# A decoder layer on eight cores: weight loads in halves of 64 rows from the first value block on, a shorter load queue, and a new order of the opening

## The chip, the cores and the metric

One Trainium2 chip (trn2), all 8 NeuronCores, one launch. Every core runs the same program on its own inputs. The time is device microseconds of the slowest core.

## What is computed

One layer of a hybrid decoder (batch 1, 512 tokens behind 16 learned meta tokens, model width 1024), float32 in and out. The reference, cut to what matters here:

```python
hn = rms_norm(h, norm_mix_pre)
q_c, kv_c, k_pe, z, xbc, dt_raw = split_cols(hn @ w_in, (384, 256, 64, 1024, 1536, 16))
attn = mla_group(q_c, kv_c, k_pe, ...)        # 8 heads; queries through w_uq, keys and values through w_ukv
ssm = ssd_group(z, xbc, dt_raw, ...)          # causal conv of width 4, silu, chunked scan with 16 heads
mix = concatenate([rms_norm(attn), ssm]) @ w_out                 # 2048 -> 1024
h = h + rms_norm(mix, norm_mix_post)
u = causal_dwconv(rms_norm(h, norm_ffn_pre) @ w_up)              # 1024 -> 5632, width 3
h = h + rms_norm((silu(u[:, :2816]) * u[:, 2816:]) @ w_down, norm_ffn_post)
return h[:, 16:]
```

## The kernel before, in words

**Split of the work.** Core c owns 64 tokens. It computes keys, values and the state-space part for all 528 positions up to its own tokens (they stand in a frame of 528 columns, `TOK`), and queries, gates, output projection and feed-forward part only for a window of 66 columns (`WIN`: its 64 tokens and 2 before them, for the convolution of width 3). Channels lie on the partitions, tokens on the free axis. So every core reads all weights, 118 blocks of up to 128 rows by 4 KB (512 KB), and multiplies each by a narrow window. For the tiles over all 528 columns (`kd`, `kv0`, `kv1`, `B0`, `B1`, `xs0` to `xs7`) input and weights are split into an upper and a lower part and multiplied three times (lines 1211 to 1213, in `tile`).

**The weight stream.** `STREAM` lists the 118 blocks in the order of their use: first the parts of the input projection, then from `uv0` on the value projection (`uv0`, `uv1`), 16 blocks of the output projection (`out8` to `out15`, `out0` to `out7`), 44 up blocks (`up0` to `up43`) and 22 down blocks (`dn0` to `dn21`); `uv0` is number 34, `up0` number 52, `dn21` number 117. SyncE issues all of them, in this order, each by `load(name)`. A load waits for two things: that the block three places ahead in the stream has landed (`QUEUED = 3`, so at most three blocks are under way), and that its place in SBUF is free (`home_at`, a ring of 17 places, later a cycle of some forty that takes in memory of finished stages). Four semaphores `block_landed_0` to `block_landed_3` count the landings in turn, 16 for each load.

**The end of the program.** From `uv0` on nothing but these loads and 128 KB of gains, in two loads of 64 rows, (and the output) moves by DMA, TensorE's instructions aside. TensorE takes up blocks in groups of four (chunk c: `up(c, 0)` to `up(c, 3)`, 16 matmuls of 66 columns a block, line 1219), VectorE and ScalarE make the gated activation, and the down blocks follow three chunks behind (`down`, line 1609, four matmuls of 512 columns a block as the trace counts them). The last seven blocks of the stream are down blocks.

**The opening.** SyncE issues `kd`, the first of the eight k-tiles of x, the vectors, `kv0`, x 1, x 2 and 3, `kv1`, x 4 and 5, x 6 and 7, `B0`, then the tables: the mask, and four tables for the rotary embedding, each a load of 64 rows into one half of the partitions (rows 0 to 63 or 64 to 127). ScalarE makes the upper parts of the weights (`upper`, line 547), the odd upper parts of x (line 558) and the squares of x (line 555); VectorE makes the lower parts of the weights (`lower`, line 816), the even upper parts of x (line 825) and all lower parts of x (line 829), and adds up the squares (lines 850, 852, 854). TensorE fills waits with products of ones (`keep_busy`, line 1228), multiplies k-tile by k-tile as x arrives, and then sums the squares over the partitions (line 1244).

**Two later places.** After the blocks `C0` and `C1` TensorE waits for the sum of the squared queries (`s_qsum`), sums it over partitions (line 1296), and turns eight tiles of the latent keys (line 1200). Between the output projection and the first up block it runs `keep_busy(8, 4)`, while VectorE makes the first of the up blocks' inputs (`x2`, line 1137).

Of the kernel before, what the change touches and what calls it, by code (L numbers as in the profile page):

```python
# [9 lines left out]
ALU = mybir.AluOpType  # L10
# [11 lines left out]
WIN = OWN + HALO  # L22
# [81 lines left out]
QUEUED = 3  # L104
X_CUTS = ((0, 1), (1, 2), (2, 4), (4, 6), (6, 8))
# [40 lines left out]
def layer(nc, x_t, x_win, weights, vectors, skip, gains, cos, sin, rope_win, score_mask, y_t):  # L146
    with ExitStack() as ctx:
# [198 lines left out]
        def landed(name):  # L346
            i = AT[name]
            return s_land[i % (QUEUED + 1)], 16 * (i // (QUEUED + 1) + 1)

# [46 lines left out]
        def _(sp):  # L396
            def load(name):
                i = AT[name]
                h = home_at(i)
                if i >= QUEUED:  # L400
                    sp.wait_ge(*landed(STREAM[i - QUEUED][0]))
                if held(h, i):
                    sp.wait_ge(s_used, held(h, i)[-1] + 1)
                elif h == RING - 1:
                    sp.wait_ge(s_sqadd, 3)
                elif h == NORM_AT:
                    sp.wait_ge(s_kvt, KKV)
                    sp.wait_ge(s_mask, 1)
                elif h == QUERY_AT:
                    sp.wait_ge(*used("uq4"))  # L410
                elif h == LENT_AT:
                    sp.wait_ge(s_cb, 1)
                elif h == LENT_AT + 1:
                    sp.wait_ge(*used("uk1"))
                sp.dma_start(home[h][:, 0:STREAM[i][1]], weights[name]).then_inc(s_land[i % (QUEUED + 1)], 16)

            def load_x(c):
                a, b = X_CUTS[c]
                sp.dma_start(x32[:, a:b, :], x_t[:, a:b, :]).then_inc(s_x[c], 16)
# [5 lines left out]
            load_x(0)  # L425
            sp.dma_start(vec[:, :], vectors).then_inc(s_vec, 16)
            load("kv0")
            load_x(1)
            load_x(2)
            load("kv1")  # L430
# [99 lines left out]
        def _(act):  # L530
# [23 lines left out]
            def squares(k):  # L554
                sc.activation(sqk[:, k, :], x32[:, k, :], ACT.Square).then_inc(s_sq, 1)
# [6 lines left out]
            upper("kd")  # L562
            act.wait_ge(s_x[0], 16)
            squares(0)
            upper("kv0")
# [3 lines left out]
            squares(1)  # L569
            act.wait_ge(s_x[2], 16)  # L570
# [3 lines left out]
            upper("kv1")  # L574
# [227 lines left out]
        def _(dve):  # L802
# [35 lines left out]
            x_parts(1)  # L838
            dve.wait_ge(s_x[2], 16)
            x_parts(2)  # L840
            x_parts(3)
            lower("kv1")
# [7 lines left out]
            ve.tensor_tensor(sqk[:, 0:4, :], sqk[:, 0:4, :], sqk[:, 4:8, :], ALU.add).then_inc(s_sqadd, 1)  # L850
            dve.wait_ge(s_sqadd, 1)
            ve.tensor_tensor(sqk[:, 0:2, :], sqk[:, 0:2, :], sqk[:, 2:4, :], ALU.add).then_inc(s_sqadd, 1)
            dve.wait_ge(s_sqadd, 2)
            ve.tensor_tensor(sqsum[:, :], sqk[:, 0, :], sqk[:, 1, :], ALU.add).then_inc(s_sqadd, 1)
# [3 lines left out]
            dve.wait_ge(s_sqadd, 3)  # L858
# [332 lines left out]
        def _(pe):  # L1191
# [34 lines left out]
            def keep_busy(n, bank):  # L1226
                for _ in range(n):
                    mm(ps[:, bank, 0:P], ones[:, :], ones[:, :], start=True, stop=True)  # L1228
# [5 lines left out]
            for ks in ((1,), (2,), (3,)):  # L1234
                tile("kd", ks, follow=True)
                tile("kv0", ks)
            tile("kv1", FRONT)
            for ks in ((4, 5), (6, 7)):
                tile("kd", ks, follow=True)
                tile("kv0", ks)  # L1240
                tile("kv1", ks)
            pe.wait_ge(s_sqadd, 3)
# [44 lines left out]
            for i in range(2):  # L1287
# [7 lines left out]
            pe.wait_ge(s_qsum, 1)  # L1295
            mm(ps[:, 4, 256:256 + WIN], ones[:, :], qsum[:, :], start=True, stop=True, skip_group_check=True)\
                .then_inc(s_qss, 1)
# [5 lines left out]
            ins.then_inc(s_kvturn, 1)  # L1303

# [286 lines left out]
            keep_busy(8, 4)  # L1591
# [154 lines left out]
```

## Time and profile before

| | us |
|---|---|
| median of 3 runs | 275.79 (275.49 to 277.23) |
| the profiled execution, its own time | 278.09 |
| its span on the slowest core, number 5 | 276.4 |
| spans of the eight cores | 271.6 to 276.4 |
| busy on core 5: TensorE, VectorE, ScalarE | 253.5, 145.6, 90.8 |

All rows below are of core 5 of the profiled execution unless they name another. Times are microseconds from the start of the span. A span is the time from the first to the last instruction; the run's own time holds 1.7 us more. Blocks are 524,288 bytes, so a rate in GB/s turns into a time for each block by division.

### The profile page before, as it was taken

To read this page: it belongs to the slowest core of one execution; us is meant where nothing else is said; L and a number is where in the kernel's file an instruction comes from. 1 tells how busy PE (TensorE), PEld (TensorE's weight loads), DVE (VectorE), ACT (ScalarE), POOL (GpSimd) and SP (SyncE) were. 2 spreads that over 40 slices of the span, in tenths; PEclk is the share of its full clock that TensorE was granted. 3 is DMA by queue.
4 is the path that set the end of the run, shared out by engine and by line. 5 is a ranking of instruction groups with operands and counts; after the bars stand their busy time and mean duration, and the time that the engine had idled before them with its cause. 6 is when DMAs were issued, how large, how long until landed. Compare 5 with 4: busy or idle time off the path is not lost.

```text
span 276.4 us, 9006 instructions; the slowest of 8 cores (271.6 to 276.4 us)
## 1 busy us (share of the span) xinstructions
PE 253.5 (92%) x4017; PEld 227.5 (82%) x4017; DVE 145.6 (53%) x300; ACT 90.8 (33%) x191; POOL 10.7 (4%) x33
## 2 busy tenths in 40 slices
PE   8699999899999799999999998996959899899992
PEld 8599988799989799999877777986949787787860
DVE  2497379982567965875472431020530555545442
ACT  3470451261634433222232334100103333342241
POOL 7122000000000000100000000000000000000000
PEclk9989999999999999999999999999997999999999
DMA  6998999897038987344799777698978898989401
GB/s 153 290 273 258 280 277 255 267 299 232 1 113 299 311 269 263 122 152 154 238 288 302 259 256 263 197 301 263 264 272 266 286 315 310 307 270 285 155 0 38
DMA packets 18704, 64.97 MB, mean 235 GB/s; under 512 B 2208, under 2 KB 2344, under 8 KB 18666
## 3 DMA queue, kind: packets, MB, share of 16 engines
q1 hardware_dynamic: 18586, 64.28, 73.3%
q8 instruction: 31, 0.51, 0.7%
q10 hardware_dynamic: 80, 0.13, 0.1%
q14 instruction: 7, 0.06, 0.1%
HBM read 64.14 MB, written 0.26 MB: 233 GB/s over the span
## 4 chain that ended last, share of the span: by engine, by line
PE 77%; DVE 8%; ACT 5%; issue 5%; DMA 3%; SPq 1%; ACTq 0%; DVEq 0%
PE ps L1219 27%; PE ps L1211 8%; PE ps L1212 7%; PE ps L1213 7%; PE ps L1609 7%; PE ps L1481 4%; PE ps L1452 3%; PE ps L1200 3%; DMA x<-x_t_d 3%; PE ps L1395 3%; DVE conv L896 3%; PE ps L1453 2%; PE ps L1326 1%; PE ps L1228 1%; DVE xpad L878 1%
## 5 line engine op out<-in xcount | busy, mean ns | idle before, releaser
L1211 PE MATMUL ps<-x_hi,weights_hi 128*128 128x264 f32 (+1 forms) x208 | 62.0, 298 | 2.6 <-DVE weights_lo L816 2.2
L1212 PE MATMUL ps<-x_lo,weights_hi 128*128 128x264 f32 (+1 forms) x208 | 59.6, 287 | 0.0
L1219 PEld LDWEIGHTS ps<-x,block 128*64 128x64 f32 x1408 | 47.7, 142 | 14.4 <-issue 13.6
L1213 PE MATMUL ps<-x_hi,weights_lo 128*128 128x264 f32 (+1 forms) x208 | 59.5, 286 | 0.0
L1219 PE MATMUL ps<-x,block 128*64 128x66 f32 x1408 | 48.2, 227 | 6.0 <-issue 5.9
L1211 PEld LDWEIGHTS ps<-x_hi,weights_hi 128*128 128x128 f32 (+1 forms) x208 | 39.1, 188 | 3.8 <-DVE weights_lo L816 2.4
L1212 PEld LDWEIGHTS ps<-x_lo,weights_hi 128*128 128x128 f32 (+1 forms) x208 | 39.1, 188 | 0.1
L1213 PEld LDWEIGHTS ps<-x_hi,weights_lo 128*128 128x128 f32 (+1 forms) x208 | 38.9, 187 | 0.0
L896 DVE SCALAR_TENSOR_TENSOR conv<-xpad,halved_taps,conv 128x528 f32<-128x528 f32 x30 | 23.0, 767 | 5.3 <-ACT conv L621 4.5
L816 DVE TENSOR_TENSOR weights_lo<-block,weights_hi 128x1024 fp32r<-128x1024 f32 (+1 forms) x13 | 16.0, 1229 | 14.9 <-ACT weights_hi L547 14.9
L1609 PE MATMUL ps<-block,act 128*64 128x512 f32 x88 | 22.9, 593 | 0.0
L1159 DVE SCALAR_TENSOR_TENSOR ffn_conv<-up,halved_gate_taps,ffn_conv 128x64 f32<-128x64 f32 x44 | 10.6, 282 | 17.9 <-ACT ffn_conv L779 17.5
L547 ACT ACTIVATE weights_hi<-block 128x1024 fp32r<-128x1024 f32 (+1 forms) x13 | 13.4, 1028 | 13.4 <-DMA block<-w_q_d 7.8
L1219 PE MATMUL ps<-x_window_normed,block 128*64 128x66 f32 (+1 forms) x416 | 14.4, 225 | 0.0
L1219 PEld LDWEIGHTS ps<-x_window_normed,block 128*64 128x64 f32 x416 | 13.0, 137 | 1.5 <-issue 0.7
L1228 PE MATMUL ps<-ones 128*128 128x128 f32 x82 | 12.5, 317 | 1.0 <-POOL stat L482 1.0
L779 ACT ACTIVATE ffn_conv<-up,halved_gate_taps 128x64 f32<-128x64 f32 x22 | 8.6, 436 | 14.2 <-DVE up L1149 14.2
L1481 PE MATMUL ps<-probs_t,kv_tok 128*64 128x106 f32 (+3 forms) x200 | 12.3, 262 | 0.8 <-ACT probs_t L715 0.8
L1228 PEld LDWEIGHTS ps<-ones 128*128 128x128 f32 x82 | 11.8, 230 | 1.1 <-POOL stat L482 1.0
L1481 PEld LDWEIGHTS ps<-probs_t,kv_tok 128*64 128x64 f32 (+1 forms) x200 | 9.4, 135 | 3.8 <-issue 0.9
L621 ACT ACTIVATE conv<-xpad,halved_taps 128x528 f32<-128x528 f32 x8 | 6.7, 832 | 17.3 <-DVE xpad L878 17.1
L878 DVE TENSOR_TENSOR xpad<-ps,rstd_b 128x528 f32<-128x528 f32 x10 | 7.0, 705 | 9.3 <-PE ps L1213 9.3
(232 smaller groups left out, 336.5 us busy)
## 6 DMA issues: line engine op xcount, KB each, us to landing
block<-w_up_d SPq DMA_DIRECT2D x44, 512.0 KB, 5.5
block<-w_dn_d SPq DMA_DIRECT2D x22, 512.0 KB, 5.5
block<-w_out_d SPq DMA_DIRECT2D x16, 512.0 KB, 5.0
block<-w_xs_d SPq DMA_DIRECT2D x8, 512.0 KB, 5.6
block<-w_z_d SPq DMA_DIRECT2D x8, 512.0 KB, 5.4
block<-w_uq_d SPq DMA_DIRECT2D x4, 512.0 KB, 5.9
x<-x_t_d SPq DMA_DIRECT2D x3, 528.0 KB, 12.0
block<-w_q_d SPq DMA_DIRECT2D x4, 384.0 KB, 7.5
```

Of the source, the lines that this page charges most:

```text
L547: sc.activation(whi[part_at(j)][:, 0:w], block_of(name), ACT.Copy).then_inc(s_hi, 1)
L816: ve.tensor_tensor(lower_of(name), block_of(name), whi[part_at(j)][:, 0:STREAM[AT[name]][1]].bitcast(F32), ALU.subtract).then_inc(s_lo, 1)
L878: ve.tensor_tensor(two(xpad[b][:, TAPS - 1:TAPS - 1 + TOK]), pair(PAIR[name]), two(rstd_b[:, :]), ALU.mult)\
L896: ins = ve.scalar_tensor_tensor(conv[b][:, :], xpad[b][:, t:t + TOK], tap(t), conv[b][:, :], ALU.mult, ALU.add)
L1159: ins = ve.scalar_tensor_tensor(cv[b % 2][:, i, :], u32[b % 2][:, i, t:t + OWN], w, cv[b % 2][:, i, :], ALU.mult, ALU.add)
L1211: mm(out, hi[:, w], xhi[:, k, c0:c1], start=k == 0, stop=False)
L1212: mm(out, hi[:, w], xlo[:, k, c0:c1], start=False, stop=False)
L1213: ins = mm(out, lo[:, w], xhi[:, k, c0:c1], start=False, stop=k == KD - 1)
L1219: ins = mm(ps[h * HP:(h + 1) * HP, bank, col0:col0 + n], w[:, h * HP:(h + 1) * HP], moving, start=first, stop=last, skip_group_check=True)
L1228: mm(ps[:, bank, 0:P], ones[:, :], ones[:, :], start=True, stop=True)
L1481: ins = mm(ps[h * HP:(h + 1) * HP, 5, ct * w:(ct + 1) * w], kv_tok[0:k, t, c:c + HP], probs_t[r % 2][0:k, t, 0:w], start=ct == 0 and t == ...
L1609: ins = mm(ps[h * OWN:(h + 1) * OWN, 6, :], act_t[:, j, :], w[:, h * BANK:(h + 1) * BANK], start=j == 0, stop=j == KF - 1)
```

## The change

- From `uv0` on (`IN_HALVES`) each block is loaded by two DMAs: rows 0 to 63 and rows 64 to 127, each of 64 rows by 4 KB. The first waits as before for the landing of the block three places ahead (and for the free place), the second for the landing of the block two places ahead. A landing lets two loads go, the second half of one block and the first half of the next, and 2.5 blocks are under way behind it in place of 3. A block's semaphore counts 32 then.
- Opening: the vectors and `kv0` are issued ahead of x 0; `kv1` ahead of x 2 and 3. ScalarE and VectorE split `kv0` and `kv1` correspondingly early. TensorE takes the first two k-tiles of `kv1` ahead of k-tile 2 of the others, behind three products of ones.
- The squares are added pairwise in four steps in place of three, the first of them once four squares are there.
- The eight turned tiles of the latent keys stand ahead of the sum of the squared queries.
- `keep_busy(8, 4)` ahead of the first up block becomes `keep_busy(6, 4)`.

```diff
+IN_HALVES = AT["uv0"]
...
-            return s_land[i % (QUEUED + 1)], 16 * (i // (QUEUED + 1) + 1)
+            return s_land[i % (QUEUED + 1)], sum(16 if b < IN_HALVES else 32 for b in range(i % (QUEUED + 1), i + 1, QUEUED + 1))
...
-                sp.dma_start(home[h][:, 0:STREAM[i][1]], weights[name]).then_inc(s_land[i % (QUEUED + 1)], 16)
+                if i < IN_HALVES:
+                    sp.dma_start(home[h][:, 0:STREAM[i][1]], weights[name]).then_inc(s_land[i % (QUEUED + 1)], 16)
+                    return
+                for half in range(2):
+                    if half:
+                        sp.wait_ge(*landed(STREAM[i - QUEUED + 1][0]))
+                    r = slice(half * HP, (half + 1) * HP)
+                    sp.dma_start(home[h][r, 0:STREAM[i][1]], weights[name][r, :]).then_inc(s_land[i % (QUEUED + 1)], 16)
...
             load("kd")
-            load_x(0)
             sp.dma_start(vec[:, :], vectors).then_inc(s_vec, 16)
             load("kv0")
+            load_x(0)
             load_x(1)
+            load("kv1")
             load_x(2)
-            load("kv1")
...
+            dve.wait_ge(s_sq, 4)
+            add_squares(1)
...
-            for ks in ((1,), (2,), (3,)):
-                tile("kd", ks, follow=True)
-                tile("kv0", ks)
-            tile("kv1", FRONT)
-            for ks in ((4, 5), (6, 7)):
+            tile("kd", (1,), follow=True)
+            tile("kv0", (1,))
+            keep_busy(3, 7)
+            tile("kv1", (0, 1))
+            for ks in ((2,), (3,), (4, 5), (6, 7)):
                 tile("kd", ks, follow=True)
                 tile("kv0", ks)
                 tile("kv1", ks)
...
-            pe.wait_ge(s_qsum, 1)
-            mm(ps[:, 4, 256:256 + WIN], ones[:, :], qsum[:, :], start=True, stop=True, skip_group_check=True)\
-                .then_inc(s_qss, 1)
             pe.wait_ge(s_kvt, KKV)
...
-            keep_busy(8, 4)
+            keep_busy(6, 4)
```

SyncE's program where the halves begin, `uv0` and the two blocks behind it, in the kernel before (`block_169` to `block_171` are places in SBUF; in brackets what the row waits for, `block_landed_n` being the landings and `block_multiplied` the free place):

```order
L415 DMA block_169<-w_uv_d 128x1024 [waits block_multiplied,block_landed_3]
L415 DMA block_170<-w_out_d 128x1024 [waits block_multiplied,block_landed_0]
L415 DMA block_171<-w_out_d 128x1024 [waits mask_ready,kv_t_ready,block_landed_1]
L415 DMA block_172<-w_out_d 128x1024 [waits block_multiplied,block_landed_2]
L415 DMA block_154<-w_out_d 128x1024 [waits block_multiplied,block_landed_3]
```

The same place now:

```order
L423 DMA block_169<-w_uv_d 64x1024 [waits block_multiplied,block_landed_3]
L423 DMA block_169<-w_uv_d 64x1024 [waits block_landed_0]
L423 DMA block_170<-w_out_d 64x1024 [waits block_multiplied,block_landed_0]
L423 DMA block_170<-w_out_d 64x1024 [waits block_landed_1]
L423 DMA block_171<-w_out_d 64x1024 [waits mask_ready,kv_t_ready,block_landed_1]
L423 DMA block_171<-w_out_d 64x1024 [waits block_landed_2]
```

Each load of 128 rows became two of 64, and the wait for the next landing moved in between them.

SyncE's opening before (`w_kv_d` stands for both `kv0` and `kv1`, `x_t_d` for x; 128x1056 is two k-tiles):

```order
L415 DMA block_154<-w_kd_d 128x640
L419 DMA x_92<-x_t_d 128x528
L426 DMA vec<-vectors_d 128x279
L415 DMA block_155<-w_kv_d 128x1024
L419 DMA x_92<-x_t_d 128x528
L419 DMA x_92<-x_t_d 128x1056
L415 DMA block_156<-w_kv_d 128x1024
L419 DMA x_92<-x_t_d 128x1056 x2
```

And now:

```order
L417 DMA block_154<-w_kd_d 128x640
L433 DMA vec<-vectors_d 128x279
L417 DMA block_155<-w_kv_d 128x1024
L427 DMA x_92<-x_t_d 128x528 x2
L417 DMA block_156<-w_kv_d 128x1024
L427 DMA x_92<-x_t_d 128x1056 x3
```

The first k-tile of x went from second to fourth place, `kv1` from behind the third load of x to ahead of it.

## Rows read from the trace of the kernel before

**Rows 1.** The page, top: span, and busy time of each engine.
```profile
span 276.4 us, 9006 instructions; the slowest of 8 cores (271.6 to 276.4 us)
PE 253.5 (92%) x4017; PEld 227.5 (82%) x4017; DVE 145.6 (53%) x300; ACT 90.8 (33%) x191; POOL 10.7 (4%) x33
```
**Rows 2.** Waits of the DMA queue's own (SyncE): total us, times, longest.
```profile
SPq L415 <- DMA block<-w_up_d: 57.6, 39, 3.6
```
**Rows 3.** Timeline of SyncE: start us, length us, instruction, how many merged.
```profile
135.68 5.63 SPq L415 DMA_DIRECT2D block<-w_up_d  x4
...
243.78 12.28 SPq L415 DMA_DIRECT2D block<-w_dn_d  x7
```
**Rows 4.** The page, DMA issues: count, KB each, median us from issue to landing.
```profile
block<-w_up_d SPq DMA_DIRECT2D x44, 512.0 KB, 5.5
```
**Rows 5.** Timeline of TensorE, the end of the down blocks.
```profile
265.38 5.31 PE L1609 MATMUL ps<-block,act 128*64 128x512 f32 x23
```
**Rows 6.** Busy time by stretch on core 5; last two numbers: DMA share, GB/s.
```profile
17.50:21.50 4.00, 4.00 (x36) 4.00 (x35) 3.96 (x5) 2.38 (x5) 1.98 (x2) 1.00 1.05 226
60.00:65.00 5.00, 5.00 (x96) 4.91 (x92) 3.16 (x5) 0.08 (x2) 0.00 (x0) 1.00 0.99 298
220.00:250.00 30.00, 29.19 (x701) 23.60 (x699) 17.61 (x74) 10.54 (x31) 0.00 (x0) 1.00 0.88 297
```
**Rows 7.** The same stretch, first on core 2, then on core 3.
```profile
17.50:21.50 4.00, 4.00 (x35) 4.00 (x34) 3.96 (x5) 2.64 (x5) 2.40 (x2) 1.00 1.05 204
...
17.50:21.50 4.00, 4.00 (x35) 4.00 (x34) 3.96 (x6) 1.92 (x4) 2.41 (x2) 1.00 1.01 244
```
**Rows 8.** Waits of TensorE from 100 to 262 us, longest group; the page, DMA queue of instructions.
```profile
PE ps L1219 <- issue: 8.4, 6, 3.4
```
```profile
q8 instruction: 31, 0.51, 0.7%
```
**Rows 9.** Timeline of ScalarE and VectorE in the opening.
```profile
9.46 1.06 ACT L547 ACTIVATE weights_hi<-block 128x1024 fp32r<-128x1024 f32 x1 [3.49 <-DMA block<-w_kv_d]
12.75 0.72 ACT L558 ACTIVATE x_hi<-x,vec 128x528 fp32r<-128x528 f32 x1
```
```profile
6.16 0.48 DVE L825 TENSOR_SCALAR x_hi<-x,vec 128x528 fp32r<-128x528 f32 x1
6.68 0.83 DVE L829 SCALAR_TENSOR_TENSOR x_lo<-x,vec,x_hi 128x528 fp32r<-128x528 f32 x1
10.55 1.23 DVE L816 TENSOR_TENSOR weights_lo<-block,weights_hi 128x1024 fp32r<-128x1024 f32 x1 [3.04 <-ACT weights_hi L547]
...
25.24 1.01 DVE L854 TENSOR_TENSOR x_square_sum<-x_square 128x528 f32<-128x528 f32 x1
```
**Rows 10.** Timeline of TensorE in the opening; then its clock by stretch (third number from the end).
```profile
7.77 0.36 PE L1211 MATMUL ps<-x_hi,weights_hi 128*80 128x264 f32 x1
...
11.83 0.39 PE L1211 MATMUL ps<-x_hi,weights_hi 128*128 128x264 f32 x1 [2.19 <-DVE weights_lo L816]
...
30.59 1.06 PE L1244 MATMUL ps<-x_square_sum,ones 128*128 128x176 f32 x6
```
```profile
10.00:15.00 5.00, 2.75 (x14) 2.49 (x15) 3.78 (x5) 3.94 (x7) 0.00 (x0) 0.76 0.98 300
15.00:20.00 5.00, 5.00 (x39) 5.00 (x39) 4.48 (x7) 4.00 (x7) 1.58 (x2) 0.90 1.01 272
```
**Rows 11.** Timeline around the turned keys: TensorE, then ScalarE's last copy of them.
```profile
54.02 0.44 PE L1296 MATMUL ps<-q_square_sum,ones 128*128 128x66 f32 x2 [1.05 <-DVE q_square_sum L938]
...
59.08 1.09 PE L1326 MATMUL ps<-q_normed,block 128*64 128x66 f32 x30
```
```profile
58.61 0.36 ACT L641 ACTIVATE kv_tok<-ps 16x256 f32<-16x256 f32 x1
```
**Rows 12.** Timeline ahead of the first up block: TensorE's filler, VectorE's first input.
```profile
197.23 2.00 PE L1228 MATMUL ps<-ones 128*128 128x128 f32 x16
```
```profile
198.40 0.29 DVE L1137 TENSOR_TENSOR x<-mix_gain_ffn,x_window_ffn 128x132 f32<-128x132 f32 x1
```

More of the change, by code:

```diff
@@ L404, in load @@
                 elif h == RING - 1:
-                    sp.wait_ge(s_sqadd, 3)
+                    sp.wait_ge(s_sqadd, 4)
                 elif h == NORM_AT:
@@ L562, in _ @@
             upper("kd")
+            upper("kv0")
             act.wait_ge(s_x[0], 16)
             squares(0)
-            upper("kv0")
             act.wait_ge(s_vec, 16)
@@ L569, in _ @@
             squares(1)
+            upper("kv1")
             act.wait_ge(s_x[2], 16)
@@ L573, in _ @@
             squares(3)
-            upper("kv1")
             act.wait_ge(s_x[3], 16)
@@ L838, in _ @@
             x_parts(1)
+            lower("kv1")
             dve.wait_ge(s_x[2], 16)
@@ L841, in _, with add_squares @@
             x_parts(3)
-            lower("kv1")
+            def add_squares(n):
+                ve.tensor_tensor(sqk[:, 0:2, :], sqk[:, 0:2, :], sqk[:, 2 * n:2 * n + 2, :], ALU.add).then_inc(s_sqadd, 1)
+            dve.wait_ge(s_sq, 4)
+            add_squares(1)
             dve.wait_ge(s_x[3], 16)
@@ L849, in _ @@
             dve.wait_ge(s_sq, KD)
-            ve.tensor_tensor(sqk[:, 0:4, :], sqk[:, 0:4, :], sqk[:, 4:8, :], ALU.add).then_inc(s_sqadd, 1)
             dve.wait_ge(s_sqadd, 1)
-            ve.tensor_tensor(sqk[:, 0:2, :], sqk[:, 0:2, :], sqk[:, 2:4, :], ALU.add).then_inc(s_sqadd, 1)
+            add_squares(2)
             dve.wait_ge(s_sqadd, 2)
+            add_squares(3)
+            dve.wait_ge(s_sqadd, 3)
             ve.tensor_tensor(sqsum[:, :], sqk[:, 0, :], sqk[:, 1, :], ALU.add).then_inc(s_sqadd, 1)
@@ L857, in _ @@
             dve.wait_ge(s_rstd, 1)
-            dve.wait_ge(s_sqadd, 3)
+            dve.wait_ge(s_sqadd, 4)
             dve.wait_ge(s_xw, 1)
@@ L1241, in _ @@
                 tile("kv1", ks)
-            pe.wait_ge(s_sqadd, 3)
+            pe.wait_ge(s_sqadd, 4)
             for i in range(3):
@@ L1303, in _ @@
             ins.then_inc(s_kvturn, 1)
+            pe.wait_ge(s_qsum, 1)
+            mm(ps[:, 4, 256:256 + WIN], ones[:, :], qsum[:, :], start=True, stop=True, skip_group_check=True)\
+                .then_inc(s_qss, 1)
             tile("xs0", FRONT)
```

## The prediction

> **What bounds the kernel now.** I read the page first: TensorE is busy for 253.5 us of a span of 276.4 us, every other engine for little over half of it or less [rows 1]. So the kernel is bound by TensorE as long as its weights are there. Whether they are is a question of the load stream, and so the DMA queue's own waits come second: from the up blocks on SyncE waits again and again for landings, 39 times for an up block alone, 57.6 us together [rows 2]. The stream thus runs at the pace of the DMA engines; the places in SBUF hold it up seldom. Third, the timelines of SyncE and of TensorE's end show how far the stream is ahead. Seven down loads are issued from 243.78 us on, the last of them 12.28 - 0.33 us later, at 255.7 us [rows 3]. A load takes 5.5 us to land [rows 4], so the last block is there at 261.2 us. TensorE's last run of down products ends at 265.38 + 5.31 = 270.7 us, and the last block's four take the last 0.9 us of it (23 in 5.31 us), so it is needed at 269.8 us [rows 5]. The whole lead at the end is 8.6 us. The stream is continuous from the fourth up block, number 55, which SyncE issues at 135.7 us [rows 3], to number 117 at 255.7 us: 62 blocks in 120.0 us, 1.94 us each. It could take 62 blocks at (120.0 + 8.6) / 62 = 2.07 us each, 253 GB/s, before TensorE waited for it. That is the number on which this change hangs.
>
> **The change, part by part. The halves.** Both halves of a block carry the same bytes in the same 4 KB rows as before, so the only questions are how fast loads of 64 rows go, and what the shorter queue does. The trace has a stretch with such loads: the rotary tables, four loads of 64 rows to one half of the partitions, beside a mask of 66 rows and blocks of 128 rows. From 17.5 to 21.5 us the DMA engines are busy without a break (share 1.05) and move 226 GB/s [rows 6]. With 128-row loads alone a share of 0.99 gives 298 GB/s, and the steady stream 297 GB/s at a share of 0.88 [rows 6]. The engines are thus as busy or busier on 64-row loads and move a quarter less; HBM can't be the reason, since the rate is lower than the one that it gives at other times. On other cores the same stretch gives 204 GB/s (core 2, the lowest of eight) and 244 GB/s (core 3, the highest) [rows 7]. The bounds for the halves are therefore 204 GB/s (2.57 us a block) on one side and, on the other, the rate of today with its 1.94 us a block, if half-height loads in a long run don't get into each other's way. I take 235 GB/s, between core 5's 226 and the highest of the eight: the tables have rows of 2 KB, half as long, and so twice the share of whatever each row costs. 524,288 bytes at 235 GB/s are 2.23 us.
>
> The Trainium skill has a rule that speaks against the change. Its page "SBUF — State Buffer", section "Door 1: The DMA port swizzle", says that partitions 0 to 63 reach only 8 of the 16 DMA ports, and gives 196 GB/s for 64 partitions against 328 for 128; the section on two DMAs to both halves adds that they gain 6% over one. By that rule, the trace agrees in direction: 226 against 298 GB/s. The page's figures would give an estimate of 208 GB/s, 2.52 us a block, and a last block 27 us late.
>
> The sum for the stream: 62 blocks at 2.23 us are 138.3 us, so the last block is issued at 135.7 + 138.3 = 274.0 us and lands 5.5 us later at 279.5 us; it was needed at 269.8 us. That is +9.7 us. What waits then is TensorE's queue, on `block_landed`, with the down products and the whole end behind it; nothing on VectorE or ScalarE can hide that. The blocks from `uv0` to `out7` have the same slower pace but are loaded long ahead of use, and the stream is empty for a while before `up0`; they cost nothing.
>
> The shorter queue by itself: behind each landing 2.5 blocks are under way in place of 3. If a load went on taking 5.5 us to land [rows 4], 2.5 blocks under way would mean 5.5 / 2.5 = 2.20 us a block, at full rate of the ports too: 62 x 0.26 = 16.1 us less the lead of 8.6, +7.5 us. If the landing time is all queue, it shrinks with the queue and the cost is nothing. With slow packets the two don't add up, since 2.5 blocks at 2.23 us are 5.6 us of work, as long as the queue of today. So I add nothing for it, but it stands as a second road to nearly the same number.
>
> **The opening.** x 0 now has as many bytes ahead of it as `kv0` had, and lands when `kv0` did, at 9.46 us [rows 9]. VectorE needs 6.68 + 0.83 - 6.16 = 1.35 us for it, so TensorE's first real product goes from 7.8 to 10.8 us, and `kv0`'s lower part is ready at 12.0 us, as now (10.55 + 1.23 = 11.8) [rows 9]. `kv1` lands when x 2 did, by 12.75 us [rows 9]; upper part 1.06, lower part 1.23 us: ready at 15.1 us. Now 23 tile-steps of six matmuls stand between 11.83 and 30.59 us; less 1.7 us for a slow clock (below) and 0.4 us of waiting that is 0.72 us each [rows 10]. Behind 15.1 us 20 steps are left: 29.5 us against 30.6 us now for the sum of squares, -1.1 us. Against it stands TensorE's clock. Around 2.19 us of waiting it fell to its lower level, 1.2 GHz (0.76 of full speed on the mean of 10 to 15 us, 0.90 of 15 to 20: 1.2 + 0.5 = 1.7 us of work lost) [rows 10], and the new order has one gap of 2.8 us, from the end of the filler at 8.0 to 10.8, and smaller ones behind it. The same stretch costs up to 1.7 us again. I take -0.5 us, between -1.5 and +1.5.
>
> **Early adds of squares.** The sum is ready at 25.24 + 1.01 = 26.25 us and needed at 30.6 us [rows 9, 10]: 4.3 us of cover; the adds are four of about 1.2 us in place of 4.6 us together. The early one delays x 4 by 1.2 us on VectorE, which TensorE reaches about 21 us. Nothing.
>
> **Turned keys first.** It removes TensorE's 1.05 us wait at 53 us [rows 11]. What is late next is ScalarE's last copy of the turned keys, which ends at 58.61 + 0.36 = 58.97 us behind a table load and three tanh; TensorE's next products start at 59.08 us [rows 11], as the code has it behind a wait for this copy (`s_ktok`). At most 0.1 us is gained; I count 0.
>
> **Less filler.** The filler ends at 197.23 + 2.00 = 199.2 us and the first input is there at 198.69 us [rows 12]; two products of ones fewer (four of sixteen passes in 2.00 us) are -0.5 us. Behind a late stream this gains nothing, since the last block decides.
>
> **The sum.** +9.7 for the stream, -0.5 for the opening (which lets the stream's first up blocks go as much earlier), 0 for the rest: +9.2 us on a span of 276.4 us. The profiled execution took 278.09 us for it, 2.3 us above the median of the runs, 275.79 us; carried over to the median, 285.0 us. No change means within 1% of the median, about what a measurement of this kernel can tell.
>
> **The rivals.** *The rate holds, and the short queue helps TensorE.* In the output projection and the up blocks TensorE waits 8.4 us in six pieces for nothing that the profile names, the longest 3.4 us [rows 8], and no block is missing then. TensorE's instructions come in by the same DMA engines, 31 loads of 16 KB [rows 8]. If these six waits are such loads behind queued weights, a queue shorter by a sixth could remove about half, since only the longest reach TensorE: -4.2 us, with -0.5 for the opening and -0.5 for the filler 270.6 us. For it: the waits are many and lie where instructions are shortest. Against it: it needs more than 253 GB/s from loads of 64 rows, and if each packet takes longer, the queue is as long in time as before.
>
> *The slower stream just fits.* If loads of 64 rows make 250 GB/s or a little more (2.1 us a block), the last block is late by 1 us or less, and the small gains pay for it: 275 us. For it: core 3's 244 GB/s is near.
>
> *The stream is much slower.* At 218 GB/s (2.40 us) and below, the last block is late by 20 us, and the time is 295 us or more. For it: core 2's 204 GB/s.
>
> *The halves do nothing either way*, since ports play no part and the waits have another cause: 275 us; it is in the second rival.
>
> **How the numbers follow.** The stream bound at 222 to 248 GB/s, my forecast: 0.43. Much slower: 0.10. Just fits or nothing: 0.17. The rate holds and the waits shrink: 0.30. So slower 0.53, within 1% 0.17, faster 0.30. The forecast's own range is 279 to 291 us. The range reaches to 269 us for the first rival and to 294 us for part of the third.
>
> **What would show it.** Right: between 220 and 250 us DMA share near 1 and 225 to 245 GB/s; SyncE's last down load issued near 273 us; TensorE waits for `block<-w_dn_d` or `w_up_d` in the last 40 us, and the busy share there falls. Opening: first product with x at about 10.8 us, sum of squares near 30 us. Turned keys: the wait at 53 us gone and a new one ahead of line 1326's successor at 59 us. Wrong: over 253 GB/s in that stretch, and a last load at 262 us or before. If the six waits without a name shrink at the same rate, the first rival holds.

## The result and the profile after

The changed kernel takes 303.09 us (median, 300.86 to 313.02) against 276.0 us for the kernel before on the same chip: 1.0935 times as long, 95% interval 1.0865 to 1.1005. In the execution of 313.02 us the cores of one die (half of the chip, four cores) ran at a lower granted clock, down to 0.805; every ratio and interval in this document leaves such executions out, the medians in us hold them. The forecast was 285.0 us, with a range of its own of 279 to 291 us and, for the rivals, up to 294 us. It is slower, as forecast, but by 26 us (1.0935 on 276.0) in place of 9. The profiled execution took 300.86 us, and what follows is its slowest core, core 2. First the page's top, as [rows 1]:

```profile
span 299.0 us, 9096 instructions; the slowest of 8 cores (295.1 to 299.0 us)
PE 260.6 (87%) x4019; PEld 230.7 (77%) x4019; DVE 145.2 (49%) x301; ACT 90.6 (30%) x191; POOL 10.9 (4%) x33
```

TensorE has as many matmuls as before (4019 and 4017 records) and a lower share of the span: it waits more. For what, its waits say (total us, times, longest):

```profile
PE ps L1234 <- DMA block<-w_up_d: 10.0, 8, 2.4
PE ps L1624 <- DMA block<-w_dn_d: 7.9, 7, 1.8
PE ps L1234 <- issue: 4.5, 4, 2.5
PE ps L1226 <- DVE x_lo L837: 3.3, 1, 3.3
```

The first two lines had no counterpart before; they are waits for weights, 14.5 to 18.8 us on the eight cores. The third answers to the 8.4 us of [rows 8] and has shrunk by half. The fourth is the opening. Next SyncE's timeline and the page's DMA issues, which answer to [rows 3, 4]:

```profile
131.72 31.49 SPq L423 DMA_DIRECT2D block<-w_up_d  x28
...
272.23 16.10 SPq L423 DMA_DIRECT2D block<-w_dn_d  x14
```
```profile
block<-w_up_d SPq DMA_DIRECT2D x88, 256.0 KB, 4.9
```

Fourteen halves are the last seven blocks. The last is issued at about 288 us; it was 255.7 us before and 274.0 us in the forecast. From there to the end of the span it is 11 us now and was 21 us before: the lead is gone. From 131.72 to 288 us are 65 blocks at 2.40 us each; the forecast had 2.23. A half lands 4.9 us after its issue, a whole block did in 5.5. And two of the stretches of [rows 6]; the last three numbers are the granted clock, the DMA share and GB/s:

```profile
17.50:21.50 4.00, 4.00 (x35) 4.00 (x35) 3.96 (x5) 2.33 (x5) 1.97 (x2) 1.00 1.06 224
...
220.00:250.00 30.00, 27.97 (x688) 23.62 (x684) 16.11 (x66) 11.34 (x33) 0.00 (x0) 1.00 0.85 220
```

This is the line to look at longest. The forecast expected 225 to 245 GB/s at a DMA share near 1: engines working without a break on slow packets, as in the first line. Core 2 has the lowest share of the eight; together they show 220 to 232 GB/s at shares of 0.85 to 0.95, median 228 at 0.91. So the rate in this stretch is just inside the forecast, and the share is not. A slow stream whose engines are idle for a tenth of the time isn't limited by their speed alone; that it also has too little queued is what the experiments have to show, as the kernel before has a share of 0.91 on the median core too. TensorE's end shows the stream from the other side (each run of four products is one block):

```profile
285.72 1.08 PE L1624 MATMUL ps<-block,act 128*64 128x512 f32 x4 [1.12 <-DMA block<-w_dn_d]
...
292.33 1.08 PE L1624 MATMUL ps<-block,act 128*64 128x512 f32 x4 [1.04 <-DMA block<-w_dn_d]
```

Four products, a wait of over 1 us, four products: one unbroken run before [rows 5], now paced by the blocks. TensorE is also busy for 7 us longer than before (260.6 against 253.5 us), at a mean granted clock of 0.965 against 0.986, but with waits for blocks to the last that isn't what sets the time.

### The profile page after: what moved, and what is told of

Same layout as the page of the kernel before. It is cut to its first block, busy times and chain, and to the rows that moved or that the text cites. A ratio compares the mean times of both kernels' runs of the same rounds, so it can differ in the third digit from the quotient of the medians.

```text
span 299.0 us, 9096 instructions; the slowest of 8 cores (295.1 to 299.0 us)
## 1 busy us (share of the span) xinstructions
PE 260.6 (87%) x4019; PEld 230.7 (77%) x4019; DVE 145.2 (49%) x301; ACT 90.6 (30%) x191; POOL 10.9 (4%) x33
## 4 chain that ended last, share of the span: by engine, by line
DMA 55%; PE 33%; ACT 4%; DVE 4%; issue 1%; SPq 1%; ACTq 0%
DMA block<-w_up_d 36%; DMA block<-w_dn_d 16%; PE ps L1226 7%; PE ps L1227 7%; PE ps L1228 7%; PE ps L1234 5%; DMA x<-x_t_d 2%; PE ps L1215 2%; PE ps L1410 2%; PE ps L1341 1%; DVE conv L911 1%; SPq L423 1%; PE ps L1243 1%; PE ps L1384 1%; DVE xpad L893 0%
## 5 line engine op out<-in xcount | busy, mean ns | idle before, releaser
L1234 PEld LDWEIGHTS ps<-x,block 128*64 128x64 f32 x1408 | 51.0, 150 | 23.7 <-issue 13.3
L1234 PE MATMUL ps<-x,block 128*64 128x66 f32 x1408 | 52.0, 235 | 14.1 <-DMA block<-w_up_d 10.0
L1624 PE MATMUL ps<-block,act 128*64 128x512 f32 x88 | 24.8, 616 | 9.3 <-DMA block<-w_dn_d 7.9
L1164 DVE TENSOR_TENSOR up<-ps,rstd_ffn 128x264 f32<-128x264 f32 x11 | 4.7, 427 | 29.4 <-PE ps L1234 22.1
L1624 PEld LDWEIGHTS ps<-block,act 128*64 128x64 f32 x88 | 5.9, 139 | 14.4 <-issue 8.5
L1243 PE MATMUL ps<-ones 128*128 128x128 f32 x84 | 13.3, 322 | 1.0 <-POOL stat L490 1.0
L1243 PEld LDWEIGHTS ps<-ones 128*128 128x128 f32 x84 | 12.4, 233 | 1.1 <-POOL stat L490 1.0
## 6 DMA issues: line engine op xcount, KB each, us to landing
x<-x_t_d SPq DMA_DIRECT2D x3, 528.0 KB, 11.9
```

Source lines behind the costliest of these rows:

```text
L1234: ins = mm(ps[h * HP:(h + 1) * HP, bank, col0:col0 + n], w[:, h * HP:(h + 1) * HP], moving, start=first, stop=last, skip_group_check=True)
L1624: ins = mm(ps[h * OWN:(h + 1) * OWN, 6, :], act_t[:, j, :], w[:, h * BANK:(h + 1) * BANK], start=j == 0, stop=j == KF - 1)
```

## The experiments

Two theories were open. *Ports*: loads of 64 rows to one half of the partitions are slow by themselves, and the shorter queue adds nothing (the forecast). *Queue*: with 2 to 2.5 blocks under way in place of 3, the time from issue to landing is not filled, whatever the form of the loads. e1, e9 and e12 are the changed kernel with parts taken back; all others are the kernel before with one thing altered (e8 and e16 with two). The table gives for each the loads from `uv0` on, the time from issue to landing (the page of the slowest core, w_up), the pace (time of the last down issue less that of the first up issue on SyncE's timeline, over the 65 blocks between), the rate and DMA share from 220 to 250 us (pace, rate and share each as the median of the eight cores), and the time against the kernel before, run beside it, with its 95% interval.

| kernel | loads | under way | landing us | us a block | GB/s, share | ratio |
|---|---|---|---|---|---|---|
| before | whole | 3 | 5.5 | 1.90 | 288, 0.91 | 1 |
| changed | rows 0-63, 64-127 | 2 to 2.5 | 4.9 | 2.39 | 228, 0.91 | 1.094 [1.087, 1.101] |
| e2 | rows 0-63, 64-127 | 2 to 2.5 | 4.9 | 2.39 | 226, 0.91 | 1.076 [1.068, 1.084] |
| e4 | rows 0-63, 64-127 | 3 | 5.6 | 2.18 | 244, 1.00 | 1.043 [1.037, 1.050] |
| e3 | columns, 2 KB rows | 2 to 2.5 | 4.5 | 2.28 | 233, 0.82 | 1.058 [1.049, 1.066] |
| e10 | columns, 2 KB rows | 3 | 5.1 | 1.98 | 265, 0.92 | 1.010 [1.004, 1.016] |
| e11 | even, odd rows | 3 | 4.8 | 2.01 | 265, 0.90 | 1.001 [0.995, 1.007] |
| e7 | whole | 2 | 4.7 | 2.33 | 226, 0.71 | 1.070 [1.055, 1.086] |
| e13 | whole | 4 | 6.9 | 1.78 | 312, 0.98 | 1.035 [1.024, 1.045] |

**e1_no_halves.** The changed kernel without its halves; all else of the change stays.
```diff
-IN_HALVES = AT["uv0"]
+IN_HALVES = len(STREAM)
```


> The changed kernel with every block loaded whole again (128 rows, 3 under way), all other edits kept. Theory 'half-height loads' and rival 'shorter queue' both put the whole loss into the halves and expect 275 to 278 us here: the opening, which the trace of the changed kernel shows some 1 to 2 us later than before, less 0.5 us for the filler. A third theory, that the new opening or the other edits carry a part of the loss, expects 280 us or more.

Measured 282.3 us, 1.013 [1.004, 1.022] against 277.5 us, which by the ratio is +3.6 us. So the halves and their queue carry most of the loss, and the other edits 1 to 6 us of it, which the forecast had as a gain of 0.5.

**e2_halves_alone.** The kernel before with the halves and their wait:
```diff
+                for half in range(2):
+                    if half:
+                        sp.wait_ge(*landed(STREAM[i - QUEUED + 1][0]))
+                    r = slice(half * HP, (half + 1) * HP)
+                    sp.dma_start(home[h][r, 0:STREAM[i][1]], weights[name][r, :]).then_inc(s_land[i % (QUEUED + 1)], 16)
```


> The kernel before with the halves alone (rows 0 to 63, rows 64 to 127, second half waits for the landing two places ahead). Half-height loads and shorter queue both expect the whole loss: 300 to 303 us, 2.3 to 2.4 us a block, 215 to 228 GB/s between 220 and 250 us. If the other edits carry a part, 297 us or less.

298.5 us, 1.076 or +21 us. With e1's +3.6 that makes the whole, 25 of 26 us.

**e3_col_halves** and **e4_halves_queue3.** Each takes one of the two suspects out: e3 cuts the columns in place of the rows, e4 drops the wait of the second half.
```diff
-                    r = slice(half * HP, (half + 1) * HP)
+                    c = slice(half * STREAM[i][1] // 2, (half + 1) * STREAM[i][1] // 2)
```
```diff
-                    if half:
-                        sp.wait_ge(*landed(STREAM[i - QUEUED + 1][0]))
```


> As the halves alone, with the same waits and the same 2.5 blocks under way, but the halves are cut by columns: two loads of 128 rows by 2 KB. Theory 'half-height loads' expects the rate of before, 270 to 300 GB/s from 220 to 250 us, and 274 to 279 us. Rival 'shorter queue' expects 295 to 303 us and about 222 GB/s. If shorter rows or twice as many loads cost something by themselves, a little between.

> Halves by rows, but both halves wait only for the landing three places ahead, so 3 blocks are under way as before. Theory 'half-height loads' expects 295 to 303 us with a DMA share of 0.95 to 1.05 and 215 to 235 GB/s. Rival 'shorter queue' expects 275 to 278 us and 270 GB/s or more.

Both are slower than before (292.8 and 289.1 us against 277.5), both faster than e2, and neither lies where either theory put it: neither theory alone. They are slow in different ways, and the last two columns of the windows tell them apart, e3 first, then e4:

```profile
220.00:250.00 30.00, 27.44 (x630) 20.73 (x626) 15.78 (x65) 9.84 (x29) 0.00 (x0) 0.94 0.83 228
```
```profile
220.00:250.00 30.00, 27.94 (x681) 22.90 (x677) 13.95 (x57) 10.20 (x29) 0.00 (x0) 1.00 0.97 242
```

e3's engines are idle for a sixth of the time (share 0.77 to 0.83 on the eight cores); e4's are saturated (0.97 to 1.02). The changed kernel's 0.85 to 0.95 lies below all of e4's with the same loads: that difference is the shorter queue. And e4 is the case that the forecast worked out: halves of 64 rows, the queue as long as before. It priced that at 2.23 us a block and +9.7 us; e4 has 2.18 us and 1.043, which is +12 us. Its slowest core has a span of 286.8 us, where the forecast's 276.4 + 9.7 makes 286.1 us.

**e7_queue2** and **e13_queue4.** Whole blocks of 128 rows; only the number under way differs, 2 or 4 from `uv0` on.
```diff
-                    sp.wait_ge(*landed(STREAM[i - QUEUED][0]))
+                    sp.wait_ge(*landed(STREAM[i - QUEUED + (i >= SHORTER)][0]))
```
```diff
-QUEUED = 3
+QUEUED = 4
...
-                    sp.wait_ge(*landed(STREAM[i - QUEUED][0]))
+                    sp.wait_ge(*landed(STREAM[i - QUEUED + (i < EARLY)][0]))
```


> The kernel before with whole blocks of 128 rows, but each waits for the block two ahead of it, so 2 blocks are under way in place of 3 from uv0 on. Theory (fewer bytes under way leave DMA engines idle, a cost of its own): share of the DMA engines at or below 0.8 between 140 and 250 us, 210 to 240 GB/s, the last block late, 285 to 295 us. Rival (the landing time is all queue and shrinks with it; only the 64-row or 2 KB pieces cost): landing of a block about 3.7 us in place of 5.5, rate 270 to 290 GB/s, time 274 to 279 us, and the nameless waits of TensorE's issue smaller than before.

> The kernel before with 4 whole blocks under way from uv0 on in place of 3. From the two depths measured (4.7 us from issue to landing with 2 under way, 5.5 with 3) each block more in the queue adds about 0.9 us: 6.3 to 6.6 us with 4, a pace of 1.6 us a block if the engines can do it. Theory (at 3 under way the pace of the stream is already that of TensorE's use, so a faster stream gives nothing and longer queues hold up TensorE's instruction loads): stream ahead earlier, share of the DMA engines 0.95 or more where it runs, TensorE's waits for issue 9 us or more, time 276 to 280 us. Rival (TensorE waits for blocks in the kernel before, so depth helps): below 273 us.

e7 is the clearest of all: not one weight load of 64 rows behind `uv0`, and 298.3 us. Its page and its window:

```profile
block<-w_up_d SPq DMA_DIRECT2D x44, 512.0 KB, 4.7
```
```profile
220.00:250.00 30.00, 25.40 (x610) 19.96 (x606) 15.54 (x64) 10.48 (x30) 0.00 (x0) 1.00 0.71 227
```

With one block fewer under way a load lands in 4.7 us in place of 5.5, not in 3.7. What doesn't shrink is time in which the engines idle (share 0.71). The pace follows: 4.7 us / 2 blocks = 2.35 us, measured 2.33; 5.5 / 3 = 1.83, measured 1.90 with the odd wait for a free place. The same division gives the changed kernel's pace. There a block's second half waits for the block two ahead, so it is the second half that paces, with 2 blocks and not 2.5 in the divisor: 4.9 / 2 = 2.45 (measured 2.39), and for e3 4.5 / 2 = 2.25 (2.28). Where both halves stand behind one wait (e4, e10, e11) the quotient, 1.6 to 1.9 us, is 0.3 to 0.4 us below the pace measured; SyncE takes 1.1 us there to issue such a pair, and how much of the rest that explains wasn't tried. There the division gives only a lower bound.

The Trainium skill, "SBUF — State Buffer", section "The DMA setup-cost knee", puts a fixed cost of roughly 2 us on each transfer. The trace agrees in kind: e7's engines make 320 GB/s while they are busy (227 / 0.71), at which two blocks take 3.3 us of the 4.7, and 1.4 us stand beside it.

e13 missed what I expected of it: 288.3 us, not within 1% of before. The stream is faster (312 GB/s) and TensorE slower. TensorE's waits, first with 4 under way (core 3), then with 2 (e7, core 4):

```profile
PE ps L1220 <- issue: 14.8, 7, 3.3
```
```profile
PE ps L1610 <- DMA block<-w_dn_d: 10.2, 9, 2.2
PE ps L1220 <- DMA block<-w_up_d: 8.8, 7, 1.9
PE ps L1220 <- issue: 2.2, 4, 0.7
```

The nameless waits of [rows 8] follow the queue on every core, all counted from 100 to 262 us: 3.8 us at most with 2 blocks under way, 5.8 to 10.1 us with 3, 11.9 to 16.0 us with 4, and 2.5 to 4.6 us in the changed kernel. No block is missing in them. A late stream could hide such waits behind those for blocks, but e4, late too, has 3.8 to 8.6 us of them with 3 blocks under way, and e14 below shortens them with no block late.

That fits TensorE's instruction loads standing behind queued weights, the first rival's mechanism; that it is these loads is inferred, as no view ties one wait to one load. Nor do the waits make all of e13's loss: at the median they grow by some 5 us of its 9 to 10. TensorE's busy time grows by another 4 us (median 251.5 to 255.5 us) at a granted clock of 0.979 in place of 0.989; why the clock is lower wasn't tried.

**e10_col_halves_queue3** and **e11_even_odd_rows.** e4's queue with other cuts. e10 cuts columns; e11 keeps 64 rows of 4 KB a load and takes every second row:
```diff
-                    r = slice(half * HP, (half + 1) * HP)
-                    sp.dma_start(home[h][r, 0:STREAM[i][1]], weights[name][r, :]).then_inc(s_land[i % (QUEUED + 1)], 16)
+                    sp.dma_start(home[h][half::2, 0:STREAM[i][1]], weights[name][half::2, :]).then_inc(s_land[i % (QUEUED + 1)], 16)
```


> The kernel before with blocks in halves of 128 rows by 2 KB from uv0 on, both halves waiting for the block three ahead (3 blocks under way throughout). Theory (the queue's length in blocks sets the pace: time from issue to landing divided by the blocks under way at the wait that paces; and a second, separate price lies in loads that reach 64 rows each): here neither applies, so 1.9 to 2.0 us a block and 276 to 281 us, against 289.1 us for the same queue with halves of 64 rows. Rival (the price is in twice as many loads and in smaller pieces, not in the rows): 286 us or more, DMA share near 1 between 170 and 250 us, 235 to 250 GB/s.

> As e4_halves_queue3 (two loads of 64 rows of 4 KB, 3 blocks under way), but the halves are the even and the odd rows, so that each load spreads over all 128 rows of the buffer. Theory (which rows a load of 64 rows reaches sets how many of the DMA engines' ways into the buffer it can use): the price of e4_halves_queue3 goes, 276 to 281 us, rate between 220 and 250 us 270 GB/s or more. Rival (64 descriptors of 4 KB in a load, or two loads in place of one, cost it whatever the rows): 286 to 291 us, 235 to 250 GB/s at a share near 1.

e11's window, on its slowest core (granted clock 0.81; the six cores at 1.00 show 243 to 277 GB/s at 0.83 to 0.97):
```profile
220.00:250.00 30.00, 29.54 (x623) 23.84 (x620) 14.21 (x57) 8.72 (x25) 0.00 (x0) 0.81 0.90 272
```

Same number of loads, same rows of 4 KB, same queue as e4, and the 12 us are gone: 1.001. The price of e4 is thus in which rows a load reaches. What the engines make per busy time (rate over share, median of the eight cores) sorts the forms: whole blocks 312 to 322 GB/s (before, e7, e13), even or odd rows 300, rows of 2 KB 290 to 292, rows 0 to 63 or 64 to 127 245 to 250. The last stand apart on every core (238 to 262); the others overlap from core to core.

The Trainium skill, "SBUF — State Buffer", section "Door 1: The DMA port swizzle", takes a row's port (which of 16 ways into SBUF it has) from four bits of its number, none of them the lowest. Worked out from that, the even rows alone reach all 16 ports; of rows 0 to 63 it says that they reach 8. The runs agree on the order. They don't agree on the size: the estimate for two halves worked out from its figures, 208 GB/s, is below the 244 that e4 sustains.

e11's stream is still slower than one of whole blocks, 2.01 us a block against 1.90; it costs nothing because that is inside the lead. e10's 1.010 can't be told from it: the intervals overlap and the rates are the same.

**e5_from_up22** and **e6_from_up38.** e2's loads for the last 39 and the last 15 blocks only.
```diff
+IN_HALVES = AT["up22"]
```
```diff
+IN_HALVES = AT["up38"]
```


> The kernel before with halves of 64 rows and 2 to 2.5 blocks queued from up22 on only, so 39 blocks in place of 62 come at the slower pace of e2_halves_alone (2.39 us a block against about 1.88 there without it, on the median core). Theory (a stream has a lead over its use, 8.6 us at the end in the trace of before, and the time grows only by what the slower pace takes beyond it): 39 x 0.50 = 19.5 us less 8.6 us is +10.9 us, about half of e2_halves_alone's +21: 284 to 291 us. Rival (the cost is a fixed one per run, for example of the first up blocks, where TensorE starves once and all behind it shifts): within 3 us of e2_halves_alone, above 294 us, or no cost at all.

> As e5_from_up22, but from up38 on only: 23 blocks (up38 to dn21 with the interleaved order) or fewer at the slower pace. The lead law gives 15 to 23 x 0.50 = 7.5 to 11.5 us less the lead of 8.6 us: between nothing and +3 us, 276 to 281 us. Rival (every slow block costs its part, no lead is eaten first): +7 us or more, 284 us or above.

1.046 [1.036, 1.055] and 0.999 [0.995, 1.002]: some 13 us for 39 blocks (expected: 11), nothing for 15, 21 us for all. (The expectation for e6 counts 15 to 23 blocks; it is 15.) A slower stream first eats its lead, 8.6 us, and only then costs; (2.39 - 1.94) x 15 = 6.8 us is inside it.

**e8_small** and **e9_opening.** The rest of the change in two parts: turned keys and filler on the kernel before; the new opening and early adds by themselves.
```diff
-            keep_busy(8, 4)
+            keep_busy(6, 4)
```
```diff
-IN_HALVES = AT["uv0"]
+IN_HALVES = len(STREAM)
...
-            keep_busy(6, 4)
+            keep_busy(8, 4)
```


> The kernel before with the turned keys ahead of the query sums and two products of ones fewer in each half of the filler at the end of the mix's sums (6 in place of 8), nothing else. Theory (both are hidden or tiny): within 1 us of the kernel before, -0.5 us at most. Rival (the shorter filler leaves a gap in which TensorE's clock falls, or the turned keys are late for ScalarE): +2 us or more, with the granted clock between 200 and 220 us below that of the kernel before on more cores.

> The changed kernel without the halves and with turned keys and filler put back as in the kernel before, so the new order of the opening and the early adds alone. Theory (the opening carries all of e1_no_halves's +3.6 us: TensorE waits 2 to 3 us behind its filler for the first x parts, its clock falls to the lower level on more cores, and the first sum comes later): 279.5 to 282.5 us, kv1's last step 2 to 3 us later than in the kernel before on the median core. Rival (the turned keys first or the shorter filler cost it, or run to run spread of the chip): within 1 us of the kernel before.

e8 1.001 [0.998, 1.004], e9 1.009 [1.006, 1.013]: the opening with the early adds is the part that costs, +2.6 us. TensorE's timeline in e9, slowest core:

```profile
10.59 0.32 PE L1226 MATMUL ps<-x_hi,weights_hi 128*80 128x264 f32 x1 [3.15 <-DVE x_lo L837]
...
11.34 1.87 PE L1243 MATMUL ps<-ones 128*128 128x128 f32 x8
...
16.00 0.83 PE L1243 MATMUL ps<-ones 128*128 128x128 f32 x6
...
31.22 1.06 PE L1259 MATMUL ps<-x_square_sum,ones 128*128 128x176 f32 x6
```

The first product with x comes at 10.59 us (forecast 10.8), behind 3.15 us of waiting; that is the earliest of the eight cores, which reach to 11.71 us. From there TensorE never waits, but 8 and 6 products of ones stand in its way, 2.7 us here. The last row's time is what the forecast put at 29.5 us, against 30.59 before [rows 10]. It is 30.39 to 32.36 us on the eight cores, 31.3 at the median. And 30.59 was the latest of eight in the kernel before; the earliest, core 0, has

```profile
27.98 1.06 PE L1244 MATMUL ps<-x_square_sum,ones 128*128 128x176 f32 x6
```

with the others between and a median of 29.05 us, so that the new opening ends 2.3 us later at the median, nearly all of e9's 2.6 us. Core 5, on whose rows the forecast rested, was one of two whose clock had fallen in the opening (0.76 from 10 to 15 us); the other six, at 1.00 throughout, had little to win. In e9 it fell on five (0.66 to 0.71).

**e12_opening_filler.** e9 with the gap filled ahead of the first product, and the two fillers behind it taken out.
```diff
-            keep_busy(20, 7)
+            keep_busy(28, 7)
...
-            keep_busy(4, 7)
...
-            keep_busy(3, 7)
```


> e9_opening (the new order of the opening and the early adds alone) with 16 more products of ones ahead of the first product with x (56 in place of 40) and the two fillers behind it (8 and 6 products of ones) taken out. Theory (the new opening costs 1.9 to 2.7 us for fillers that stand in the path where nothing is waited for, and 0.7 to 1.3 us for the lower clock behind the gap of 3 to 4 us): kv1 done at 29.0 to 30.0 us in place of 31.5, time 276.5 to 279 us, within 0.5% of the kernel before of the same call. Rival (the late x parts cost it, since the first product with x comes 2 to 3 us later than before): 280 us or more.

A miss: 1.019 [1.014, 1.024]. The opening itself does what was expected in part: the sum starts at 29.88 to 31.79 us, 0.8 us earlier at the median than in e9. But where the fillers stood, a wait appears (core 4):

```profile
11.09 0.32 PE L1226 MATMUL ps<-x_hi,weights_hi 128*80 128x264 f32 x1 [0.65 <-DVE x_lo L837]
...
15.98 0.39 PE L1226 MATMUL ps<-x_hi,weights_hi 128*128 128x264 f32 x1 [0.85 <-DVE weights_lo L824]
```

`kv1`'s lower part is ready at 15.94 us here (15.2 to 16.7 us on the eight cores; forecast 15.1), and 20 steps of 0.72 us behind it can't end before 30.3 us. So most of the opening's loss isn't the fillers, since without them and with the clock at 1.00 on six cores only 0.8 us comes back.

The 1.019 itself says little of the edit: in each of its four executions two cores of one die have a mean granted clock of 0.93 to 0.957, in the profiled one 0.81 from 220 to 250 us, far from the edit, and they end last. Without the cores whose mean clock is below 0.965, the last core ends 1.5 us later than in the kernel before (277.9 against 276.4 us, medians), for e9 2.8 us later. Whether the edit has a part in the low clock stays open.

**e14_short_12**, **e15_short_20**, **e16_short_12_small.** If a short queue gives TensorE time back and costs only beyond the lead, a short stretch of it should win. These have 2 blocks under way for 12 or 20 blocks where the nameless waits were longest, and e16 adds e8's edits.
```diff
+SHORT = range(AT["up0"] + 26, AT["up0"] + 38)
...
-                    sp.wait_ge(*landed(STREAM[i - QUEUED][0]))
+                    sp.wait_ge(*landed(STREAM[i - QUEUED + (i in SHORT)][0]))
```


> The kernel before with 2 blocks under way in place of 3 for 12 blocks of the up and down stream (27th to 38th, dn4 to up29), issued from about 178 to 203 us, and 3 for all others. Theory (TensorE's nameless waits are its instruction loads behind queued weights, and the stream has a lead of 8.6 us at the end): the stream loses 12 x 0.45 = 5.4 us of its lead, TensorE loses less by nameless waits in that stretch (1 us or less in place of 2.5 us between 185 and 200 us), time 1 to 3 us below the kernel before: 0.989 to 0.997. Rival (the waits only move, or the lead is used up): 0.997 to 1.01.

> As e14_short_12 with 20 blocks (dn4 to up34), issued from about 178 to 220 us. Theory: the waits between 200 and 220 us (4.6 us) shrink too, but the lead loses 20 x 0.45 = 9.0 us, which with 2 to 3 us that TensorE comes earlier is more than the 8.6 us there are: gain and loss nearly cancel, ratio 0.995 to 1.01. Rival (the stream waits for a free place in the ring in that stretch anyway, so the short queue costs nothing there): 0.98 to 0.99, better than e14_short_12.

> e14_short_12 and e8_small together. Theory: the two add, 0 to 0.5 us below e14_short_12. Rival: the small edits cost 2 us or more, which shows in both.

e14 takes 0.991 [0.988, 0.994] of the time of the kernel before, some 2.5 us less; e16 is the same within its interval, 0.992 [0.989, 0.996]; e15 is 1.003 [1.001, 1.006]. So there is a version a little faster than both kernels, by less than 1%. The waits of e14, then of e15, on the slowest core of each:

```profile
PE ps L1220 <- issue: 5.4, 4, 2.1
PE ps L1610 <- DMA block<-w_dn_d: 1.6, 4, 0.8
```
```profile
PE ps L1610 <- DMA block<-w_dn_d: 5.1, 6, 1.4
PE ps L1220 <- DMA block<-w_up_d: 3.2, 2, 2.8
PE ps L1220 <- issue: 1.6, 3, 1.1
```

Twelve blocks use up the lead (waits for weights appear on three of the eight cores, 1.6 us here) and shorten the nameless waits: from 175 to 210 us, where the short stretch lies and no core waits for a block, they are 0 to 2.9 us on the eight cores against 2.2 to 6.0 us before. Twenty shorten them further over the whole kernel and pay 2.7 to 8.3 us of waits for weights. Both ratios lie where they were expected.

## Why the prediction was right or wrong

**The bound and the lead: right.** The stream's lead of 8.6 us and the limit of 2.07 us a block sort the kernels of the table up to 3 blocks under way: before, e10 and e11 below it are within about 1%, e2, e3, e4, e7 and the changed kernel above it lose, and e6, slow for 15 blocks only, loses nothing. The lead was read on core 5 alone.

**The halves, 235 GB/s, +9.7 us: right for what it priced.** e4 is that case: 2.18 us a block, share 1.00, +12 us. e11 shows that the cause is the half of the partitions that a load reaches.

**The shorter queue: this is the step that failed.** The forecast had its mechanism, priced it too low (+7.5 us alone), and then added nothing, because "the two don't add up, since 2.5 blocks at 2.23 us are 5.6 us of work, as long as the queue of today". Two errors stand in that. The wait that paces is the second half's, so the divisor is 2 and not 2.5. And time from issue to landing isn't all work in a queue: part of it passes with the engines idle, share 0.71 in e7, so that a shorter queue loses rate even where packets are slow (share 0.91 in e2, 1.00 in e4). By itself a queue of 2 whole blocks is worth 1.070 (e7), some 20 us, and the change's own queue, with rows of 2 KB, some 13 us (e3 against e10); with halves of 64 rows, e2 against e4, it adds 9 us to their 12. The term put at 0 was 9 us.

**The port rule of the Trainium skill, "SBUF — State Buffer", last block 27 us late by the estimate:** it came nearer to the time than my own number, by luck. At 2.52 us a block it would have needed engines at full share and 208 GB/s; e4 at full share makes 244, and e7 comes close to the changed kernel's pace (2.33 against 2.39 us) without a single half.

**The opening, -0.5 us between -1.5 and +1.5: wrong.** It is +2.6 us. The clock fell behind the gap as written. Missed were that core 5's 30.59 us was the latest of eight and no measure of the others (median 29.05); that the first product with x comes after 10.8 us on six of the eight cores in e9 (median 11.3); and the fillers (1.9 to 2.7 us), which no longer bridge a wait. Of these e12 took out only the fillers, and 0.8 us came back, since `kv1` is the next wait.

**The early adds and the turned keys, 0; the filler, 0 behind a late stream: not contradicted.** In the changed kernel the wait of [rows 11] has become one of 0.60 us for ScalarE's last copy, the successor that the forecast named. e8 is 1.001, with an interval of almost 1 us to either side, too wide to tell 0 from the 0.5 us of the filler. The early adds were never run without the new opening; no wait for the sum of squares stands ahead of the last row of e9 above.

**The rivals.** The first, at 0.30, has a mechanism that fits the nameless waits at 2, 3 and 4 blocks, and the wrong sign in sum: its condition, more than 253 GB/s, wasn't met. The short queue shortened those waits by 4 us and cost over 20 by the pace. "Much slower" (2.40 us a block, 295 us and above) is what happened, and 0.10 was too little for it, since the shorter queue, named two paragraphs earlier as "a second road", was not counted into it.

**The sum as measured.** Halves of 64 rows +12, the shorter queue with them +9, the opening with the rest +3.6: 25 of the 26 us.

## What to carry to other kernels

Price a load queue by the wait that paces it: time from issue to landing over the blocks under way at that wait, and compare it with the pace that the consumer needs plus the lead; don't assume that a landing time shrinks in step with the queue. When two costs act on one stream, take its rate apart into rate per busy time and DMA share: halves of 64 rows lowered the first (312 to 245 GB/s), the shorter queue the second (1.00 to 0.91 with them, 0.91 to 0.71 with whole blocks). Read the share on all cores, as one core can be 0.06 from the median. Read a term that depends on one core's opening or clock on all cores before it is priced.

## What the runs showed that was not expected

A longer queue of loads makes the stream faster and TensorE slower: 4 blocks of 512 KB under way make 312 GB/s and cost 1.035, with 12 to 16 us of waits that no row names. Of the depths tried the best is 3 for most of the stream and 2 for a stretch that the lead can pay for. And loads of 64 rows cost this kernel nothing if these are every second row (e11, 1.001), where the same bytes in one half of the partitions cost 1.043.
